# Reordering the first stage of a two-block transformer kernel: gates, token-major values, weight splits

**Profiler page.** One profiled execution on the slowest core, in us unless ns is written; L12 is line 12 of the kernel. 1 busy time (PEld: TensorE's weight loads), 2 busy tenths in 40 slices (PEclk: granted clock), 3 DMA queues, 4 the chain that ended last, 5 costly groups with the idle time before them and its releaser, 6 DMA issues.

```text
span 905.7 us, 12742 instructions
## 1 busy us (share of the span) xinstructions
PE 894.0 (99%) x5426; PEld 761.5 (84%) x5426; DVE 604.6 (67%) x723; ACT 456.3 (50%) x554; POOL 95.4 (11%) x94
## 2 busy tenths in 40 slices
PE   8999999999999999999999999999999999999997
PEld 8989888788888887888888878778788888888885
DVE  5899896676566557778857564655556566664665
ACT  6675564564444447555443355443355555444443
POOL 2041231100000000000126310110100000000000
PEclk9999999999999999999999999999999999999999
DMA  9654324246555543654564544344454356445531
GB/s 331 248 205 147 126 63 170 88 163 230 198 194 198 197 190 140 221 186 149 208 221 167 185 159 167 140 186 184 171 200 142 141 194 234 171 183 216 186 140 46
DMA packets 26088, 160.45 MB, mean 177 GB/s; under 512 B 3576, under 2 KB 4232, under 8 KB 8240
## 3 DMA queue, kind: packets, MB, share of 16 engines
q1 hardware_dynamic: 23616, 153.40, 46.3%
q0 software_dynamic: 2272, 6.24, 2.1%
q10 hardware_dynamic: 144, 0.00, 0.0%
HBM read 158.57 MB, written 2.63 MB: 178 GB/s over the span
## 4 chain that ended last, share of the span: by engine, by line
PE 81%; DVE 13%; ACT 3%; issue 2%; DMA 1%; POOL 0%; POOLq 0%; SPq 0%; DVEq 0%; ACTq 0%
PE banks L501 33%; PE banks L469 21%; PE banks L472 10%; DVE t_wl L1620 5%; PE banks L573 3%; PE banks L529 2%; PE banks L424 2%; PE banks L443 2%; PE banks L1019 2%; DVE t_cout L1649 2%; PE banks L412 1%; PE banks L765 1%; ACT t_wh L1139 1%; PE banks L969 1%; PE banks L1101 1%
## 5 line engine op out<-in xcount | busy, mean ns | idle before, releaser
L1620 DVE TENSOR_TENSOR t_wl<-t_raw,t_wh 128x2048 fp32r<-128x2048 f32 x136 | 312.4, 2318 | 117.0 <-ACT t_wh L1139 115.8
L469 PE MATMUL banks<-t_hx,t_wh 128*128 128x512 f32 x992 | 312.0, 396 | 0.0
L1139 ACT CAST t_wh<-t_raw 128x2048 fp32r<-128x2048 f32 x136 | 255.6, 1907 | 12.3 <-DMA t_raw<-in_W 7.6
L472 PEld LDWEIGHTS banks<-t_hx,t_wl 128*128 128x128 f32 x992 | 186.3, 188 | 43.7
L472 PE MATMUL banks<-t_hx,t_wl 128*128 128x256 f32 x992 | 194.9, 278 | 0.0
L469 PEld LDWEIGHTS banks<-t_hx,t_wh 128*128 128x128 f32 x992 | 153.3, 189 | 2.4
L501 PE MATMUL banks<-t_wh,t_hx 128*128 128x512 f32 x320 | 102.0, 395 | 0.0
L501 PEld LDWEIGHTS banks<-t_wh,t_hx 128*128 128x128 f32 x320 | 59.5, 188 | 12.7 <-issue 0.6
L501 PE MATMUL banks<-t_wl,t_hx 128*128 128x512 f32 x160 | 61.1, 390 | 0.0
L2251 POOL TENSOR_TENSOR t_st<-t_st,t_half 128x1 f32<-128x1 f32 (+1 forms) x18 | 10.6, 591 | 435.5 <-DVE t_st L1649 425.8
L1471 ACT COPY t_hold<-banks 128x512 f32<-128x512 f32 x28 | 16.4, 585 | 67.4 <-PE banks L472 56.2
(11 more groups left out here) (322 smaller groups left out, 1340.4 us busy)
## 6 DMA issues: line engine op xcount, KB each, us to landing
t_raw<-in_W SPq DMA_DIRECT2D x139, 1024.0 KB, 4.8
t_raw<-in_W SPq DMA_DIRECT2D x8, 256.0 KB, 6.5
t_raw<-in_W SPq DMA_DIRECT2D x4, 512.0 KB, 8.8
skew<-scr POOLq DMA_DIRECT2D x1, 1536.0 KB, 13.0
t_cout<-in_xT SPq DMA_DIRECT2D x4, 256.0 KB, 5.6
t_x<-in_x SPq DMA_DIRECT2D x2, 512.0 KB, 9.7
t_tab<-in_tab POOLq DMA_DIRECT2D x1, 640.0 KB, 7.4
out<-t_xt SPq DMA_DIRECT2D x2, 320.0 KB, 2.3
```

The costliest lines, as they stand in the source:

```text
L469: e.matmul(bank[b + c], M.wh[:, h, wk], M.hx[:, k, :, :].rearrange("p a s -> p (a s)"), start=k == 0, stop=False)
L472: m = e.matmul(bank[b + c][:, 0:S], M.wl[:, h, wk], M.hh[:, k, :], start=False, stop=k == 7)
L1139: e.copy(M.wh[:, h, :], M.raw[:, r, :]).then_inc(q.sem, q.tick(("hi", i)))
L1620: e.tensor_tensor(M.wl[:, h, :], M.raw[:, r, :], M.wh[:, h, :].bitcast(F32), ALU.subtract).then_inc(q.sem, q.tick(("lo", i)))
```

**Starting point.**

| what | before |
|---|---|
| median of 3 runs | 907.49 us (906.86 to 907.72) |
| profiled execution, time | 907.49 us |
| profiled execution, span | 905.7 us |
| mean granted TensorE clock | 0.999 |
| TensorE products busy | 894.0 us (99%) |
| VectorE busy | 604.6 us (67%) |
| ScalarE busy | 456.3 us (50%) |
| GpSimd busy | 95.4 us (11%) |

**Task.**

```python
h = rms_norm(x, pre_mix_norm[l])
proj = jnp.einsum('bsd,dc->bsc', h, w_in[l])
att_q, att_k, att_v, gdn_qkv, gdn_z, gdn_a, gdn_b = jnp.split(proj, split_points, axis=-1)
o_att = moba_attention(...)      # 8 heads of 64, causal, with a relative bias
o_gdn = gated_deltanet(...)      # below
mix = jnp.einsum('bsc,cd->bsd', jnp.concatenate([o_att, o_gdn], axis=-1), w_out[l])

# gated_deltanet
qkv = causal_depthwise_conv_silu(qkv, conv_w)          # 4 taps
q = l2_normalize(q) * (dh ** -0.5); k = l2_normalize(k)
beta = jax.nn.sigmoid(b)
g = -jnp.exp(A_log) * jax.nn.softplus(a + dt_bias)
# chunks of 64: decays from cumsum(g), a triangular solve, a scan over the chunks
o = o * lax.rsqrt(jnp.mean(o * o, axis=-1, keepdims=True) + EPS) * norm_w * jax.nn.silu(z)
```

**Modification.** Nothing is computed differently; operations change places. On TensorE the hook with the roots, gates and bias row moves from the 12th matmul of unit 2 to the 36th of unit 1, and the value transposes (`token_major(2)`) from behind the first query/key unit to between the two halves of z. ScalarE squares x, and VectorE makes the mean square and the fold, before they split unit 2. ScalarE applies the last SiLU and copies the values earlier. VectorE runs the last unit's taps before the splits and norms that stood ahead of them, puts a split ahead of the query scaling, and moves one split in the attention stage from behind the third level to before the first softmax norm.

```diff
 # TensorE
-                    if mid and n_ == 11:
+                    if mid and n_ == 35:
                         mid()
...
-                        mid=(None, None, roots_and_gates, None, None, queries_and_keys)[u])
+                        mid=(None, roots_and_gates, None, None, None, queries_and_keys)[u])
...
-            c_block("z", x_in, [(AC, ("zz", t)) for t in range(2)])
+            c_block("z", x_in, [(AC, ("zz", t)) for t in range(2)], lambda: token_major(2))
             b_unit(("qk", 0), DV, ("qk", 0), to=0)
-            token_major(2)
 # ScalarE
-            hi_halves()
             for t in range(2):
...
                 e.activation(..., M.x[:, t, :], ACT.Square, ...)
+            hi_halves()
             q.wait_ge(PE, "roots")
...
                 elif u == 5:
                     silu_of(4)
+                    silu_of(5)
...
             next_unit()
+            token_major(2)
             next_unit()
             for c in range(2):
-                if c:
-                    silu_of(5)
...
             next_unit()
-            token_major(2)
 # VectorE
-            lo_piece(0, 2)
-            lo_piece(1, 2)
             for t in range(2):
                 ... ("ms", "in", t)
...
             e.tensor_reduce(M.fold, ...)
+            lo_piece(0, 2)
+            lo_piece(1, 2)
...
-                elif u == 5:
-                    next_unit()
-                    ... (sums of squares, "rn0", "rn1")
-                    next_unit()
                 for k in range(1, 4):
                     ... (taps)
                 if u == 3:
                     ... (decays)
+                elif u == 5:
+                    next_unit()
+                    ... (sums of squares, "rn0", "rn1")
+
+            next_unit()
             q.wait_ge(PO, "rk")
             ... (nk, kb)
+            next_unit()
             q.wait_ge(PO, "rq")
             ... (nq)
-            next_unit()
...
             att_scores(0)
             att_scores(1)
+            next_unit()
             att_norm(0)
             att_norm(1)
...
                 att_out(l)
-                if l >= 1:
+                if l == 1:
                     next_unit()
```

More of the change, by code:

```diff
@@ L1805, in vector @@
                                 ALU.subtract, ALU.min, ("dU", g))
+                elif u == 5:
+                    next_unit()
+                    for c in range(2):
+                        for w in range(2):
+                            q.wait_ge(AC, ("sq", w, c))
+                    e.tensor_reduce(M.rn, heads(M.sq), AXX, ALU.add).then_inc(q.sem, q.tick("rn0"))
+                    q.wait_ge(q, "rn0")
+                    ts(rq, rq, EPS, 64.0, ALU.add, ALU.mult, "rn1")
+                    ts(rk, rk, EPS, None, ALU.add, None, "rn1")
+            next_unit()
             q.wait_ge(PO, "rk")
```

**Estimate beforehand.** The prediction took TensorE as the bound, busy 894.0 of 905.7 us. Its terms, -1.0 + 0.5 + 0.7 = +0.2 us on 907.49 us, gave 907.7 us, range 905.9 to 909.3 us.

**Outcome.** New time over old: 1.0056, so slower.

The change makes the kernel slower: 912.06 us (911.33 to 912.87, 4 runs) against 907.17 us before, a ratio of 1.0056 with a 95% interval of 1.0038 to 1.0074. The forecast was 907.7 us, at most 909.3 us.

What follows compares the result with a forecast made beforehand.

Steps and rivals of the forecast that it cites:

- A lead of 2.1 us for VectorE's chain: Before the gates: gates come 24 matmuls (2.9 us) earlier, VectorE splits the third weight unit first, chain starts 2.1 us earlier.
- The 0.8 us wait for VectorE's bank reads: Transposes inside the sixth convolution unit: their 0.8 us wait for banks VectorE still reads is removed.
- 0.5 us lost in the middle of z: Second half of z: VectorE runs the last taps before the split it needs; 0.5 us put on TensorE's wait.
- that case's end at 60.2 us: Split for z's second half: ends at 58.2 us, or up to 60.2 us if ScalarE's copies hold the taps back.
- 0.7 us lost in the attention stage: Attention stage: one more split, about 2.2 us, precedes the chain ending with t_xt's write; its reader loses 0.7 us.
- the key transposes, where the forecast had a gain: Key transposes: perhaps half of their 0.4 us wait for ScalarE is removed, within the 1.0 us won.

Runs made afterwards that it cites:

- early moves alone: Kernel before with only the roots, gates and bias hook in unit 1, and x squares, mean squares and fold ahead of unit 2's split: 908.89 us.

**Why the prediction was wrong.**

The forecast was 907.7 us, no change; the kernel takes 912.06 us. **The main cause is that the change makes TensorE ask, at two places, for what is not yet there: it stands at the moved roots or, failing that, in the middle of z, and then runs at the half clock for about 3 us. The whole change stood 0.92 and 1.27 us at the roots. With the roots' hook put back and all else kept, that halt was gone, TensorE stood 1.58 and 0.67 us in the middle of z instead, and the kernel still took 911.92 us.** The brake in z is mainly VectorE's new order: with the split of weight unit 7 put behind the last taps, the second half of z began at 61.1 to 62.8 us in the four traces that have it. That order, with the last SiLU earlier on ScalarE, put alone into the kernel before, made TensorE wait 3.35 us in one piece for the split, and the kernel took 911.00 us, against 906.35 us for the kernel before, measured beside it. The moved attention split adds about 1.2 us.

- **A lead of 2.1 us for VectorE's chain, from gates that move forward by 2.9 us: this step failed, and the sum held no term for a wait of TensorE at the moved roots.** It read VectorE's 3.23 us of idleness, ended by TensorE's gates, as time to be had. But the gates need the mean squares of x, and x and the identity had not landed: ScalarE, now at the squares first, waited 2.39 and 1.18 us for x, TensorE 0.92 us for the identity and 1.27 us for the second root. VectorE read the gates at 24.95 us, against 24.45 us before; counted from TensorE's first product of unit 1 (15.25 and 16.16 us) that is 1.4 us later and not 2.1 us earlier. Up to the decays behind unit 3 the whole change lost 4.2 us, the halt and the half clock behind it. The trace before showed no wait for x, since ScalarE was still casting until about 18.5 us. The early moves alone cost 2.5 us (908.89 against 906.35 us).
- **The 0.8 us wait for VectorE's bank reads, counted as won: it went, for another reason.** TensorE came late to it. With the hook put back and the rest of the change kept, it was there again (0.38 us of TensorE's idleness, as before).
- **0.5 us lost in the middle of z: close in number by luck.** In the whole change TensorE waited 0.45 us there, but only because it came late from the roots; with the roots' hook back it waited 2.25 us. The forecast named the way to it, that ScalarE's copies hold the taps back, and put that case's end at 60.2 us with VectorE 2.1 us ahead. There was no lead, and the case came: VectorE stood idle for ScalarE's first tap, 1.33 us in the whole change and 1.89 us with the moves around z alone, because eight copies and squares stood ahead of it, and the split ended at 62.7 us. In the kernel before, the split itself filled that gap. All the moves around z alone (the transposes, the SiLU and copies, VectorE's order) took 909.60 us; with that split back ahead of the taps, 907.77 us. The 1.4 us that are left stand beside a wait of 1.80 us of the moved transposes for the last SiLU.
- **0.7 us lost in the attention stage: right in kind, somewhat small.** TensorE waited 1.0 us for t_xt in the whole change and 0.88 us with that move alone, which cost 1.2 us (907.53 against 906.35 us); the split dropped later gave nothing back.
- **What the sum left out.** First, the key transposes, where the forecast had a gain: VectorE now stands 2.83 us for GpSimd's roots and takes a split of 2.29 us before the query scaling, and TensorE waits 0.7 us for the scaled queries; with the moves around z alone it came later and did not wait there. Second, the clock: after some of the halts the granted clock is 0.50 for about 3 us. With VectorE's order alone 8 products of 512 columns took 3.43 us from 61.43 to 64.86 us, where they take 8 x 0.227 = 1.8 us at full clock, so 1.6 us more.

The costs do not add. Alone, the early moves cost 2.5 us, the moves around z 3.25 us, the attention split 1.2 us, about 7 us together; the whole change costs 4.9 us against the kernel before beside it (907.17 us, 4 runs) and 5.7 us against 906.35 us. TensorE waits at the roots or in the middle of z, and what it loses at the first it need not lose again at the second. A trace of the whole change, read by its longest waits, would have put the blame on the roots alone.

The whole change without the moves around z was not run, so how the loss divides between the two brakes stays open; from the parts alone it would stand at about 906.35 + 2.5 + 1.2 = 910 us, an estimate.

**What to carry to other kernels.**

Idle time in a trace says only what came last. Before an operation is moved forward, look up when each of its inputs lands, also those whose arrival some other work hid. An operation that seems to sit between two steps of a chain may be filling a wait of the chain for another engine: moved behind, it can add its whole length. And where a slow engine can stop a fast one at two places, undo each alone: the place with the long wait in the trace need not be the one that sets the time.

**What was not expected of the hardware.**

TensorE's granted clock fell to 0.50 (the 1.2 GHz level of the two) after halts that were short and had work between them: 0.92 and 1.27 us with two products between in the whole change (0.50 in the window 26:28), 1.58 and 0.67 us with six transposes between in the moves around z alone (0.50 in 61:63). After a single halt of 3.35 us, with VectorE's order around z alone, it fell too (0.50 in 63:65). After a single halt of 1.80 us, with split 7 put back, it stayed at 1.00, and so it did in the profiled execution of the early moves alone, after 0.65 and 1.06 us. Those early moves alone also had the widest spread of any kernel here, 906.72 to 910.36 us in 10 runs, where the attention split alone had 907.10 to 907.76 us. The seven of the ten at 908.43 us and above have a mean granted clock of 0.995 or 0.996, the two shortest 0.998 and 0.999; but the profiled one, 907.11 us, has 0.996 from a fall ahead of the roots (0.50 in 8:10), so the mean does not say where the clock fell.

The Trainium skill ("TensorE: Matmul & The Clock Gate", "Part 1: The HAM clock gate") says that the array runs at one of two rates, falls to the half one when it has been idle, and that how many products run slowly at a kernel's start differs between runs of one kernel. The two levels agree with the windows here (1.00 and 0.50, with mixed windows at the edges); the fall came here also where products stood between two halts. The start agrees too: eight products that began at 9.29 us took 1.91 us in the trace before, and the same eight, begun at 9.38 us, 1.29 us with the moves around z alone, whose kernel does not differ up to there. That the spread of the early moves comes from the clock is not shown by these runs.
